# An eight-core convolution and FFN trunk on Trainium2: all result stores issued ahead of u's moves, the u states stored from GpSimd's queue, FFN's first weight slab in a buffer of its own, norm 2 and the first and last stages in another order

**Trace summary.** The page is one execution under the profiler, slowest core; times in us unless marked ns, Lnnn a source line. Parts: engine busy times, 40 slices in busy tenths (PEclk is TensorE's granted clock), DMA queues, the critical chain, the costliest instruction groups (busy, mean ns, idle before and its releaser), DMA issues.

```text
span 882.1 us, 14157 instructions; the slowest of 8 cores (873.4 to 882.1 us)
## 1 busy us (share of the span) xinstructions
PE 824.4 (93%) x4920; PEld 814.4 (92%) x4920; DVE 377.2 (43%) x689; ACT 242.8 (28%) x491; POOL 133.5 (15%) x187
## 2 busy tenths in 40 slices
PE   3899998999999999999999649998899999999996
PEld 2799998999999999999999649998899999999995
DVE  2257788741112222222378437687521222222236
ACT  3522256331110011113553103365211100111232
POOL 1000003600000000001530100015200010000233
PEclk9999999999999999999999959999999999999998
DMA  8548695336433544339545955741564346444424
GB/s 229 197 138 248 129 275 152 107 96 189 136 98 100 161 143 144 109 101 271 165 144 155 320 155 132 242 150 37 156 190 144 100 132 188 138 142 129 141 103 174
DMA packets 38260, 138.02 MB, mean 156 GB/s; under 512 B 8096, under 2 KB 18720, under 8 KB 29088
## 3 DMA queue, kind: packets, MB, share of 16 engines
q0 software_dynamic: 17520, 99.88, 37.5%
q1 hardware_dynamic: 20384, 36.71, 15.0%
q10 hardware_dynamic: 288, 0.52, 0.2%
HBM read 118.88 MB, written 10.03 MB: 146 GB/s over the span
## 4 chain that ended last, share of the span: by engine, by line
PE 78%; DMA 9%; DVE 4%; issue 3%; SPq 3%; ACT 2%; POOL 1%; DVEq 0%; POOLq 0%; ACTq 0%
PE ps L323 67%; PE ps L342 6%; DMA wsl<-w 4%; PE ps L358 3%; DMA yT<-X 3%; DMA xin<-xT 1%; SPq L1073 1%; DVE X L779 1%; PE ps L313 1%; DMA hT<-wd 1%; DVE hT L640 1%; DVE X L647 1%; SPq L1065 1%; DVE tmp L762 1%; ACT sq L467 1%
## 5 line engine op out<-in xcount | busy, mean ns | idle before, releaser
L323 PE MATMUL ps<-hT,wsl 128*128 128x384 f32 (+1 forms) x3072 | 515.1, 328 | 11.0 <-DMA wsl<-w 10.1
L323 PEld LDWEIGHTS ps<-hT,wsl 128*128 128x128 f32 x3072 | 508.6, 189 | 15.2 <-issue 15.0
L323 PE MATMUL ps<-yfT,wsl 128*128 128x384 f32 (+1 forms) x1176 | 198.8, 328 | 1.9 <-DMA wsl<-w 1.8
L323 PEld LDWEIGHTS ps<-yfT,wsl 128*128 128x128 f32 x1176 | 195.9, 188 | 2.9 <-issue 2.8
L787 DVE TENSOR_TENSOR yfT<-ps,tmp 128x384 fp32r<-128x384 f32 (+1 forms) x132 | 70.5, 536 | 269.1 <-PE ps L323 257.9
L604 ACT ACTIVATE tmp<-ps 128x384 f32<-128x384 f32 (+1 forms) x132 | 62.4, 474 | 358.4 <-PE ps L323 358.3
L936 POOL DMA_DIRECT2D wsl<-w x71 | 38.9, 549 | 468.8 <-PE ps L323 458.0
L793 DVE TENSOR_TENSOR X<-X,ps 128x384 f32<-128x384 f32 (+1 forms) x96 | 50.5, 531 | 107.7 <-PE ps L323 82.7
L467 ACT ACTIVATE sq<-X 128x384 fp32r<-128x384 f32 (+1 forms) x96 | 46.6, 505 | 81.3 <-DVE X L793 50.5
L342 PE MATMUL ps<-cbuf,yfT 128*128 128x288 f32 (+1 forms) x216 | 38.8, 338 | 19.7 <-DVE cbuf L693 19.7
L342 PEld LDWEIGHTS ps<-cbuf,yfT 128*128 128x128 f32 x216 | 37.1, 200 | 20.3 <-issue 19.8
(11 more groups left out here) (54 smaller groups left out, 388.0 us busy)
## 6 DMA issues: line engine op xcount, KB each, us to landing
wsl<-w POOLq DMA_DIRECT2D x71, 1024.0 KB, 6.7
wsl<-wd POOLq DMA_DIRECT2D x28, 704.0 KB, 5.1
X<-xT SPq DMA_DIRECT2D x10, 768.0 KB, 13.6
xin<-xT SPq DMA_DIRECT2D x8, 768.0 KB, 15.5
yT<-X SPq DMA_DIRECT2D x6, 768.0 KB, 13.8
yT<-X SPq DMA_DIRECT2D x8, 384.0 KB, 2.4
hT<-wd POOLq DMA_DIRECT2D x4, 704.0 KB, 10.3
cbuf<-yfT SPq DMA_DIRECT2D x16, 144.0 KB, 10.6
```

Of the source, the lines that this page charges most:

```text
L323: mm = e.matmul(ps[:, k, 0:n1 - n0], wsl[:, n % NSLOT, (kc * mw + m) * 128:(kc * mw + m + 1) * 128], src(bi, kc), start=(kc == 0), stop=(k ...
```

**Old kernel.**

- median of three runs: 883.25 us
- the profiled execution's own time: 883.99 us
- its span, slowest core (all cores): 882.1 us (873.4 to 882.1 us)
- PE busy: 824.4 us, 93%
- DVE, ACT, POOL busy: 377.2, 242.8, 133.5 us
- chain of waits: PE, DMA, SyncE's queue: 78%, 9%, 3%

**Computes.**

```python
def layer(x, hist_a, hist_b, g_mix, w_in, conv_a_w, conv_b_w, conv_b_bias, ln_b_g, ln_b_b,
          w_out, g_ffn, w_gate, w_up, w_down):
    h = rmsnorm(x, g_mix)
    z = jnp.einsum('btd,dc->btc', h, w_in)
    b_gate, c_gate, v, glu_val, glu_gate = jnp.split(z, 5, axis=-1)
    conv_a, new_a = causal_dwconv(c_gate * v, hist_a, conv_a_w)      # width 3
    y_a = b_gate * conv_a
    u_b = glu_val * jax.nn.sigmoid(glu_gate)
    conv_b, new_b = causal_dwconv(u_b, hist_b, conv_b_w)             # width 31; new_b is the last 30 u
    y_b = jax.nn.silu(layernorm(conv_b + conv_b_bias, ln_b_g, ln_b_b))
    x = x + jnp.einsum('btc,cd->btd', jnp.concatenate([y_a, y_b], axis=-1), w_out)
    h2 = rmsnorm(x, g_ffn)
    f = jax.nn.silu(jnp.einsum('btd,df->btf', h2, w_gate)) * jnp.einsum('btd,df->btf', h2, w_up)
    x = x + jnp.einsum('btf,fd->btd', f, w_down)
    return x, new_a, new_b
# then a final rmsnorm; d_model 1024, group width 512, d_ff 2816, all fp32
# prompts: 8 x 2048 tokens; samples: 128 x 8 tokens with their conv histories
```

**Patch.** Five things change. (1) In g = 1 SyncE issues all six stores of g = 0's results before the first move of u. (2) The states of u leave from GpSimd's queue, one transfer for each channel chunk in place of two on SyncE's, with the eight last prompt columns and the sample columns together. (3) FFN's first slab of each group is loaded into rows 8 and 9 of `yfT` (`head`) once the convolution has read its weights there, outside the ring. (4) The statistics of norm 2 for block bi are taken after unit 4 of the next block, not 2, and their application moves later. (5) At the start slab 1 is asked for ahead of the wait for x, and x's blocks 1 and 2 each wait for the block before; at the end the first two output chunks of the last down projection are computed for all blocks before the rest (`END_UNITS`).

```diff
     for _hf in range(2):
-        SLABS += [("w8", 14 + _hf * 11 + c, 2048) for c in range(11)]
+        SLABS += [("w8", 14 + _hf * 11 + c, 2048) for c in range(1 - _hf, 11)]
         SLABS += [("wd", _hf * 8 + dc, 1408) for dc in range(8 if (_g, _hf) != (NG - 1, 1) else NSLOT)]
-PER_G = 14 + 2 * 19
+PER_G = 14 + 2 * 19 - 1
...
 def slab_ffn(g, hf, c):
-    return g * PER_G + 14 + hf * 19 + c
+    return g * PER_G + 13 + hf * 19 + c
...
 def slab_down(g, hf, dc):
-    return g * PER_G + 14 + hf * 19 + 11 + dc
+    return g * PER_G + 13 + hf * 19 + 11 + dc
...
+END_UNITS = [(dc, bi) for dc in range(2) for bi in range(NB)] + [(dc, bi) for bi in range(NB) for dc in range(2, 8)]
...
                 n0, n1 = GROUPS[g][3][bi]
-                w.wait_ge(*after("slab_in", n))
+                if n is None:
+                    w.wait_ge(*after("head_in", g))
+                    weights = head
+                else:
+                    w.wait_ge(*after("slab_in", n))
+                    weights = wsl[:, n % NSLOT, :]
                 k = bank((name, *key, bi), (freed_by, *key, bi))
...
                     w.wait_ge(*after(*ready(bi, kc)))
-                    mm = e.matmul(ps[:, k, 0:n1 - n0], wsl[:, n % NSLOT, (kc * mw + m) * 128:(kc * mw + m + 1) * 128],
+                    mm = e.matmul(ps[:, k, 0:n1 - n0], weights[:, (kc * mw + m) * 128:(kc * mw + m + 1) * 128],
                                   src(bi, kc), start=(kc == 0), stop=(kc == kcs - 1))
...
                         unit(slab_out(g, dc // 2), dc % 2, 8, ys, g, "out", (g, dc), bi, "x_out", y, free=(dc % 2 == 1 and bi == NB - 1))
-                        if dc == 2 and bi:
+                        if dc == 4 and bi:
                             stat(g, "n2", bi - 1)
...
                     for i, (c, bi) in enumerate(ffn_units(hf)):
-                        unit(slab_ffn(g, hf, c), 0, 8, hs, g, "fg", (g, hf, c), bi, "silu", h2)
+                        n = None if (hf, c) == (0, 0) else slab_ffn(g, hf, c)
+                        unit(n, 0, 8, hs, g, "fg", (g, hf, c), bi, "silu", h2)
                         if hf == 0 and i == 1:
                             stat(g, "n2", NB - 1)
-                        unit(slab_ffn(g, hf, c), 1, 8, hs, g, "fu", (g, hf, c), bi, "f", h2, free=(bi == NB - 1))
+                        unit(n, 1, 8, hs, g, "fu", (g, hf, c), bi, "f", h2, free=(n is not None and bi == NB - 1))
                     f = lambda bi, kc: ("f", g, hf, kc, bi)
...
                             stat(g + 1, "n1", (dc - 2) // 2, 4 * (dc % 2), 4 * (dc % 2) + 3)
-            for bi in range(NB):
-                for dc in range(8):
-                    end_unit(dc, bi)
-                    if bi and dc == 2:
-                        stat(NG - 1, "fin", bi - 1)
+            for dc, bi in END_UNITS:
+                end_unit(dc, bi)
+                if bi and dc == 4:
+                    stat(NG - 1, "fin", bi - 1)
             stat(NG - 1, "fin", NB - 1)
...
                     for dc in range(8):
-                        if bi and dc == 3:
+                        if bi and dc == 5:
                             root(g, "n2", bi - 1, bcr)
...
                         root(g + 1, "n1", dc // 2 - 2, bcr)
-            for bi in range(NB):
-                for dc in range(8):
-                    if bi and dc == 3:
-                        root(NG - 1, "fin", bi - 1, bcf)
-                    square(NG - 1, "fin", dc, bi)
+            for dc, bi in END_UNITS:
+                if bi and dc == 5:
+                    root(NG - 1, "fin", bi - 1, bcf)
+                square(NG - 1, "fin", dc, bi)
             root(NG - 1, "fin", NB - 1, bcf)
...
                             ln_apply(g, 2, dc - 1)
-                        if bi and dc >= 4:
-                            for kc in range(2 * (dc - 4), 2 * (dc - 3)):
-                                apply_h(g, "n2", bi - 1, kc)
+                        if bi == 1 and dc >= 6:
+                            apply_h(g, "n2", 0, dc - 6)
+                        if bi == 2 and dc < 3:
+                            apply_h(g, "n2", 0, 2 * dc + 2)
+                            apply_h(g, "n2", 0, 2 * dc + 3)
+                for kc in range(8):
+                    apply_h(g, "n2", 1, kc)
                 gate_f(g, 0, 0, 0)
...
                                 apply_h(g + 1, "n1", dc // 2 - 2, kc)
-            for bi in range(NB):
-                for dc in range(8):
-                    add_down(NG - 1, 1, dc, bi)
-                    if bi and dc >= 4:
-                        for n in range(2 * (dc - 4), 2 * (dc - 3)):
-                            apply_out(NG - 1, bi - 1, n)
+            for dc, bi in END_UNITS:
+                add_down(NG - 1, 1, dc, bi)
+                if bi == 1 and dc >= 6 or bi == 2 and 2 <= dc < 5:
+                    for n in range(2 * (dc - 6), 2 * (dc - 5)) if bi == 1 else range(2 * dc, 2 * dc + 2):
+                        if n < 8:
+                            apply_out(NG - 1, 0, n)
+                if bi == 2 and dc >= 6:
+                    for n in range(2 * (dc - 6), 2 * (dc - 5)):
+                        apply_out(NG - 1, 1, n)
+            for n in range(4, 8):
+                apply_out(NG - 1, 1, n)
             for dc in range(8):
...
+            def store_u_state(g, j):
+                N, S = GROUPS[g][1:3]
+                u = cbT[:, j, 0:P * (N + S)].rearrange("c (p n) -> c p n", p=P).bitcast(F32)
+                for bi in range(NB):
+                    w.wait_ge(*after("u", g, j, bi))
+                name = "us_st%d" % j
+                e.dma_start(out=us_o.rearrange("c (j p n) -> c j p n", j=4, p=P)[:, j], in_=u[:, :, N - HIST:N + S]).then_inc(
+                    sem[name], hit(name, ("us_st", j), by=16))
...
                     sem["slab_in0"], hit("slab_in0", *ends, by=16))
+            load_slab(1)
             for i in range(4):
                 w.wait_ge(*after("x_in", 0, i))
-            for n in range(1, NSLOT):
+            for n in range(2, NSLOT):
                 load_slab(n)
...
                     if j == 1 and GROUPS[g][2]:
+                        for cj in range(4):
+                            store_u_state(g, cj)
                         load_history(g, 3)
+                for q in range(2):
+                    w.wait_ge(*after("conv", g, 3, q))
+                e.dma_start(out=head, in_=w8_d[14]).then_inc(sem["head_in%d" % g], hit("head_in%d" % g, ("head_in", g), by=16))
                 for jj in range(2):
...
                 for hf in range(2):
-                    for c in range(11):
+                    for c in range(1 - hf, 11):
                         ahead(slab_ffn(g, hf, c))
...
                 e.dma_start(out=end_slab(dc), in_=wd_d[8 + dc]).then_inc(sem[name], hit(name, ("end_in", dc - NSLOT), by=16))
-            for bi in range(NB):
-                for dc in range(1, 7):
+            for dc, bi in END_UNITS:
+                if 1 <= dc <= 6:
                     add_square(NG - 1, "fin", dc, bi)
...
                         w.wait_ge(*after("fu", g - 1, 1, 10, bi))
+                    elif bi:
+                        w.wait_ge(*after("x_in", 0, x_load(0, bi - 1, 7)))
                     for d0 in range(0, 8, step):
...
                                 in_=cbT[32 * q:32 * q + 32, j, 0:P * W].bitcast(F32)).then_inc(sem[name], hit(name, *ends, by=16))
-                if S:
-                    u = cbT[:, j, 0:P * W].rearrange("c (p n) -> c p n", n=W).bitcast(F32)
-                    name = "nbp_out%d" % j
-                    e.dma_start(out=nbp_o.rearrange("c (j p n) -> c j p n", j=4, p=P)[:, j], in_=u[:, :, N - HIST:N]).then_inc(
-                        sem[name], hit(name, ("nbp_out", j), by=16))
-                    name = "us_st%d" % j
-                    e.dma_start(out=us_o.rearrange("c (j p x) -> c j p x", j=4, p=P)[:, j], in_=u[:, :, N:W]).then_inc(
-                        sem[name], hit(name, ("us_st", g, j), by=16))
...
                 if S:
-                    w.wait_ge(*after("nbp_out", j))
-                    w.wait_ge(*after("us_st", g, j))
+                    w.wait_ge(*after("us_st", j))
                 for q in range(4):
...
+                if g:
+                    for bi in range(NB):
+                        for h in range(2):
+                            w.wait_ge(*after("o", g - 1, bi, 4 * h + 3))
+                            store_block(e, g - 1, bi, 4 * h, 4 * h + 4, "y_out%d_%d" % (bi, h), ("y_out", g - 1, bi, h))
                 for j in range(4):
-                    for bi, h in [[(0, 0), (0, 1), (1, 0), (1, 1)], [(2, 0)], [(2, 1)], []][j] if g else []:
-                        w.wait_ge(*after("o", g - 1, bi, 4 * h + 3))
-                        store_block(e, g - 1, bi, 4 * h, 4 * h + 4, "y_out%d_%d" % (bi, h), ("y_out", g - 1, bi, h))
                     move_u(g, j)
...
```

(14 more changed lines are left out.)

**Forecast.** The prediction took TensorE to bound the kernel except in a few gaps. Gains of 13, 4, 3, 2 and 1 us sum to 23 us, 2 us come back: 883 - 21 = 862 us, in a range of 853 to 873.

**Outcome.** New time over old: 0.9839, so faster.

Five runs of the changed kernel had a median of 870.79 us, five of the kernel before 884.04 us; the ratio is 0.9839, 95% interval 0.9817 to 0.9862. That is 13 us, inside the range of 853 to 873, though 9 us above the predicted 862. One of the five runs after, 902.25 us, was in the chip's slower state, in which the cores of one die show a lower clock (0.92 to 0.95 here); ratios and intervals use the other runs only.

The account below looks back on a forecast made before the run.

Parts of the forecast that it names:

- the last store could be issued 25 us earlier: Ahead of g = 1's convolution: with all stores first and u's states on GpSimd's queue, issue some 25 us before 507.8 us.
- g = 1's convolution start 13 us earlier: Largest gap of TensorE, 19.7 us: the convolution starts near 507 us and not at 520, 13 us less.
- the forecast of 507 us: Estimated start of g = 1's convolution, in place of 520 us.
- The clock, counted as nothing: At g = 1's convolution: the gap left is enough for the clock to fall as before, so no gain is counted.
- about 7 us of waits would stay: Ahead of g = 1's convolution: about 7 us of the 19.7 us gap stay.
- 10.4 MB have to pass at 312 GB/s: Ahead of g = 1's convolution, from about 470 us: stores, u's first move, slabs and histories need 34 us.
- Norm 2, 4 us: Norm 2's statistics wait 5.0 us for GpSimd's sums; two units, 2.6 us, cover nearly all: 4 us gained.
- the slab's own buffer, 3 us: Waits for slabs, 11.9 us at the start and ahead of both FFNs: the own buffer takes about 3 us off.
- 2 us given back: Loss of 2 us: norm 2's 16 applications follow the last add together, and stores of u's states run with slabs.
- The new start, 2 us gained: Slab waits at the start: about 2 us off, since x's block 1 still has to come before unit 1.
- The end, 1 us: Last down projection waits 1.5 us for weights; the new order takes 1 us off, the tail stays.
- The feared other side: u's first move lands no earlier than 518 us, delayed norm stalls both FFNs 4 us each; kernel takes 884 us.

**Why the prediction came out inside its range, and where it was off.**

**The main cause.** The kernel went from 884.04 to 870.79 us. More than half of the gain comes from the stretch from the last part of g = 1's norm 1 to the end of its convolution: 100.2 to 89.6 us as the mean of the cores. Its cause is above all that u's states, small stores of the last columns of the convolution's input, no longer leave from SyncE's queue ahead of the last result store. The order of the stores alone let the convolution start 13 us earlier (505.2 against 518.5 us as the cores' mean), but then one state took SyncE 10.5 us to issue ahead of u's second move, and PE stood still for 13.0 us all the same, in two parts. With the states on GpSimd's queue and the result stores left in their old order the stretch was 92.4 us and the kernel took 875.04 us against 881.77 us (ratio 0.9918), with both changed 90.9 us and 876.39 against 884.89 us (0.9907), with the stores reordered and the states left 96.7 us and 881.75 against 884.89 us (0.9966). With the queue the states also changed from two transfers for each channel chunk to one, and these two were not run apart. The second cause is norm 2's later place: with its old place put back in the changed kernel, the stretch from b to the end of g = 1's FFN is 4.5 us longer and the time is 875.3 us.

**The forecast that the last store could be issued 25 us earlier and g = 1's convolution start 13 us earlier.** The prediction read the 5.48 us that SyncE spent on issuing one state, and that was the right row, but it credited the order of the stores as much as the states and never split them. The last store left at 488.9 us on the slowest core, 19 us earlier and not 25; the states alone brought its issue from 507.8 to 492.1 us. Asking for it still earlier bought little, 1.5 us of the stretch, since the DMA engines were full there in every order, and a store issued sooner takes longer to land: 10.0 us when it was issued at 507.8 us, 17.7 us at 492.1. The start itself came close to the forecast of 507 us for the slowest core: 510.1 us there, 10.0 earlier, and 11.7 earlier as the mean of the cores. But the stretch gained 10.6 us, not 13. Two more things took from it. First, the gap came back as a second one that was not foreseen: VectorE waits for u's move of channel chunk 2 before it builds the convolution's weights of chunk 1, and that move landed at 520.4 us on the slowest core. Second, the clock.

**The clock, counted as nothing.** With half of g = 0's results left unwritten no wait was left and the stretch took 80.1 us. Before, it took 100.2 us with 18.0 us of waits, so 2.1 us were lost beside them; after, 89.6 us with 6.3 us of waits, so 3.2 us. With half the bytes the granted clock was 1.00 all through the stretch; after the change it was 0.98, 0.85 and 0.83 in the three windows of 10 us from 500 to 530 us. The 3.2 us are mainly clock: PE's busy time times the share of the clock that was missing, summed over windows of 0.5 us from 480 to 570 us, is an estimate of its price, and gives 2.5 us before, 3.3 us after and none with half the bytes, as the cores' mean. Before, the clock was low for most of a gap of 18 us in which PE did nothing; after, it is low mostly while PE works again, and on four of the eight cores it falls a second time. So the shorter waits gave none of its price back, and the zero was off by about 1 us. The estimate that about 7 us of waits would stay was good (6.3).

**That bytes set what stays.** The prediction had argued that 10.4 MB have to pass at 312 GB/s before the convolution can start. That mechanism was right: with 2.4 MB less to store the waits in that stretch went to zero, and the ratio from 0.9839 to 0.9764.

**Norm 2, 4 us, and the slab's own buffer, 3 us, with 2 us given back by VectorE and by the stores of states beside the slabs.** The first two came out near their size in g = 1 alone: 4.5 us for the norm by putting it back, 2.7 us for the rest of that stretch. For the norm there is luck in it. The 4 us were taken from 5.0 us of waits for GpSimd's sums, but 1.5 of these are the final norm's and 1.0 are g = 0's. The norm put back in g = 1 brought a wait of 2.4 us and, by the estimate above, 1.3 us of slower clock, which the prediction did not count. Of the 2 us given back 0.6 showed: with the two changes to stores and states alone that stretch took 278.2 us, where it was 277.6; the later application of the norm cost nothing, as PE has no wait at all from 560 to 700 us on the slowest core. But in g = 0 almost nothing came (0.9 us), since there a new wait of 4.1 us for a slab of the output projection appeared, where before all waits for slabs from the output projection on were 2.8 us.

**The new start, 2 us gained.** This is the step with the wrong sign: it cost 2.7 us. The prediction knew that x's block 1 "still has to come before unit 1", but took its arrival as unchanged. Before, it was issued with all other loads by 6.5 us, and PE took up its sums at 24.3 us without a wait; after, it was issued only when block 0 had landed, at 15.2 us, and it landed at 30.9 us. The early slab was of no use to a PE that stood at block 1's statistics; on the slowest core PE's waits for ScalarE's squares rose from 11.2 to 16.8 us there, while the 6.8 us of waits for slabs went and 2.3 us for VectorE came. So all its waits rose only from 18.0 to 19.1 us. The granted clock, 1.00 there on the slowest core before, was 0.91 from 15 to 31 us and 0.84 from 31 to 44 us. But it falls there with the old start too, on three cores before and on six in the kernel with only the stores and states changed, whose start took 98.6 us; so how the 2.7 us divide between waits and clock is not settled. With the old start in the changed kernel the start took 98.5 us again and the time was 868.09 us; the early slab and the serial loads of x were put back together, so which of them costs is argued from the chain, not shown. The Trainium skill, page "DMA: Bandwidth & Descriptors", section "Queues, rings and completion order", has it that each DMA engine takes turns between the queues that have work. No run here shows the turns themselves, but it fits: with slabs 2 and 3 on GpSimd's queue beside it, x's block 1 took 15.3 us to land.

**The end, 1 us.** It was 0.2 us: the wait for weights of 1.5 us went, but the last down projection's stretch rose by 0.8 us while the tail after it fell by 1.0 us.

**The sum.** Forecast were 21 us. The terms as measured by stretch give 16.2 us: the start is 5 us worse than forecast, the convolution 2, the end 1, and the FFN 3 better. So the time lies in the range partly because errors of both signs met. Of the rest, 1.4 us are that the metric is the slowest core: the cores lie 10.0 us apart (before 8.7), and the slowest gained 14.8 us. The remaining step to 13 is that the profiled execution was 2 us faster than the median of the changed kernel.

**The feared other side** was that u's first move lands only after 518 us and that the later norm stalls both FFNs. The first move landed at 509.4 us on the slowest core. It was the move of chunk 2 that landed at 520 us, and by then PE had done a chunk of convolution. The norm stalled neither FFN: in both, PE waits for nothing of it.

**What to carry to other kernels.**

Before reordering transfers in a queue, look at what it costs the engine to issue each of them, in the stretch where the DMA engines are full: even a small one can hold up all that stand behind it, and moving it to another queue may give what a new order doesn't. When the DMA engines are full up to the end of a gap, an earlier issue brings only what lets PE start on a part; the rest needs fewer bytes. Do not make a load wait for another if anything early in the program order hangs on its arrival: an order that favours one tensor has to be checked against the order in which every engine's program asks for them.

**What the runs showed of the hardware.**

The time to issue one and the same small transfer is not fixed. The state of 64 KB in rows of 128 bytes took SyncE 4.11 and 5.48 us to issue before, while the DMA engines were full, and under 0.6 us twice after that; it took up to 10.46 us in the kernel with only the stores moved; the rows of the two kernels for it (duration in ns, minimum, median, maximum):

```profile
L1073 SPq DMA_DIRECT2D us_out<-yfT x4: 556/2346/5482, 489.3 to 533.1; - x4
L1073 SPq DMA_DIRECT2D us_out<-yfT x4: 722/3753/10457, 489.7 to 530.5; - x4
```

From GpSimd's queue, merged with the prompt's columns to 80 KB in rows of 160 bytes, it took 0.75 to 0.77 us in the changed kernel, though the DMA engines were just as full:

```profile
L975 POOL DMA_DIRECT2D us_out<-yfT x4: 750/758/770, 507.2 to 509.4; - x4
```

It is not only short rows: in the same stretch SyncE took up to 4.42 us to issue a result store of 768 KB before, and 0.54 to 3.63 us for a move of 128 KB after.

The Trainium skill, page "DMA: Bandwidth & Descriptors", section "Issuing engines are not separate DMA queues", says that issuing from several engines only saves the sequencer's time to start a transfer, and that this is usually small beside the transfer. The traces agree with the first half: from 470 to 520 us the slowest core moved 13.85 MB at 277 GB/s before and 13.93 MB at 279 GB/s after. On the second the measurement decides: before, issuing a state took up to 5.48 us where its landing took 8.5 us in the median, and taking the states off SyncE's queue was worth about 7 us of the kernel. What part of it comes from the other queue and what from having one transfer in place of two stays open, as the two were never run apart; the packets under 512 bytes in the whole span fell from 8,096 to 3,936 with the change.

The granted clock went down in PE's gaps at g = 1's convolution, or just as PE took up work again, in every kernel that had them, and waits of 6.3 us in two parts cost as much of it as one of 18 us: 3.3 against 2.5 us by the estimate above. In the kernel with the result stores left in their old order, with one gap of 10.3 us, the same estimate is 2.3 us. The clock falls at the start too, where PE waits for x, with either order of the loads.
